# Attention's two query halves run as one stream of 28 key blocks, with a denominator tile for each half

**Profiler page.** How to read it: one execution, slowest core, us unless ns; L and a number is a source line. 1 busy time by engine, 2 the same in 40 slices (tenths; PEclk the granted TensorE clock), 3 DMA queues, 4 the chain that set the end, 5 groups by cost and what they waited for, 6 DMA issues and landing times.

```text
span 2991.6 us, 42171 instructions; the slowest of 8 cores (2952.2 to 2991.6 us)
## 1 busy us (share of the span) xinstructions
PE 2354.6 (79%) x15032; PEld 1382.4 (46%) x15032; DVE 1097.9 (37%) x1960; ACT 1044.7 (35%) x1819; POOL 465.7 (16%) x528
## 2 busy tenths in 40 slices
PE   1389977877877778598999958866889999796865
PEld 1235433333333333243444436644667676564643
DVE  3536651454655555421111662211213222221211
ACT  4134521565666666511010313212324332331321
POOL 1000000000000000000000012313232424132311
PEclk9577887877989998699999978988989999998988
DMA  9989997999998896889986678998989898999996
GB/s 223 168 153 182 182 142 122 116 123 122 126 120 118 121 122 87 109 118 144 152 118 112 203 196 207 191 221 183 204 190 223 192 230 194 173 169 175 158 173 114
DMA packets 97401, 476.99 MB, mean 159 GB/s; under 512 B 40408, under 2 KB 40664, under 8 KB 58992
## 3 DMA queue, kind: packets, MB, share of 16 engines
q0 software_dynamic: 84160, 429.05, 84.4%
q1 hardware_dynamic: 13040, 45.26, 5.8%
HBM read 880.89 MB, written 161.60 MB: 348 GB/s over the span
## 4 chain that ended last, share of the span: by engine, by line
DMA 40%; PE 36%; ACT 9%; issue 6%; DVE 6%; POOL 1%; another core or an unknown queue 1%; DVEq 0%; ACTq 0%; POOLq 0%; SPq 0%
DMA D_out<-big 22%; PE ps L467 14%; PE ps L1249 5%; DMA big<-D_w_ada 4%; PE ps L2228 4%; DMA big<-D_w_up_e 4%; DMA big<-D_w_pab 4%; PE ps L1834 4%; ACT big L2259 2%; DMA big<-D_xs,big 2%; DMA big<-D_x_ctx 1%; PE ps L1527 1%; PE ps L1530 1%; DMA big<-D_w_head 1%; PE ps L1546 1%
## 5 line engine op out<-in xcount | busy, mean ns | idle before, releaser
L2228 PE MATMUL ps<-big 128*128 128x256 bf16 x4992 | 599.2, 284 | 128.3 <-DVE big L2288 59.7
L467 PE MATMUL ps<-big 128*128 128x512 bf16 (+2 forms) x2752 | 622.3, 387 | 39.0 <-DMA big<-D_w_pab 23.9
L2228 PEld LDWEIGHTS ps<-big 128*128 128x128 bf16 x4992 | 503.5, 101 | 228.1 <-issue 148.0
L2259 ACT ACTIVATE big<-ps,big 128x256 bf16<-128x256 bf16 x624 | 288.4, 599 | 428.6 <-PE ps L2208 428.6
L467 PEld LDWEIGHTS ps<-big 128*128 128x128 bf16 (+1 forms) x2752 | 266.4, 101 | 368.5 <-issue 133.2
L2288 DVE SCALAR_TENSOR_TENSOR big<-ps,big 128x512 f32<-128x512 f32 x312 | 222.2, 747 | 342.3 <-DMA D_out<-big 251.9
L1249 PE MATMUL ps<-big 128*128 128x512 bf16 x1024 | 280.2, 413 | 22.8 <-DMA big<-D_w_head 22.0
L2242 PE MATMUL ps<-big 128*128 128x512 bf16 x1248 | 287.5, 386 | 10.5 <-ACT big L2259 6.4
L2281 DVE TENSOR_TENSOR big<-ps,big 128x512 bf16<-128x512 f32 x78 | 53.8, 692 | 559.1 <-PE ps L2228 444.9
L2162 POOL DMA_INDIRECT D_out<-big x78 | 125.2, 1605 | 641.8 <-DVE big L2288 450.8
L2242 PEld LDWEIGHTS ps<-big 128*128 128x128 bf16 x1248 | 120.9, 100 | 160.7 <-issue 33.5
(11 more groups left out here) (316 smaller groups left out, 2453.6 us busy)
## 6 DMA issues: line engine op xcount, KB each, us to landing
big<-D_w_down_e POOLq DMA_DIRECT2D x22, 2048.0 KB
big<-D_w_gate_e POOLq DMA_DIRECT2D x21, 2048.0 KB
big<-D_w_up_e POOLq DMA_DIRECT2D x21, 2048.0 KB
big<-D_w_ada POOLq DMA_DIRECT2D x14, 2048.0 KB, 28.1
D_bf_up<-D_w_up_e POOLq DMA_DIRECT2D x11, 2048.0 KB, 52.2
D_bf_gate<-D_w_gate_e POOLq DMA_DIRECT2D x11, 2048.0 KB, 70.8
big<-D_bf_up POOLq DMA_DIRECT2D x11, 2048.0 KB
big<-D_bf_gate POOLq DMA_DIRECT2D x11, 2048.0 KB
```

The costliest lines, as they stand in the source:

```text
L467: i = pe.matmul(bank(b)[0:m, 0:n], w[:, kc, m0:m0 + m], rhs[:, kc, t0:t0 + n], start=(kc == 0), stop=(kc == nk - 1))
L2228: i = pe.matmul(bank(b)[:, h * CAP:(h + 1) * CAP], w[:, kc, fc * 128:(fc + 1) * 128], xgT[s % 2][:, kc, :], start=(kc == 0), stop=(kc == K ...
L2259: i = a.activation(xgT[s % 2][:, kc, :], pb[:, c * CAP:(c + 1) * CAP], AF.Identity, bias=sh_m[:, kc:kc + 1], scale=gsc_m[:, kc:kc + 1])
```

**Timings so far.**

| what | before |
|---|---|
| median of the runs | 3010.19 us |
| the profiled execution | 2993.18 us, span 2991.6 us on core 3 |
| spans of the cores | 2952.2 to 2991.6 us, granted clock 0.877 to 0.896 |
| busy in the span | TensorE 79%, VectorE 37%, ScalarE 35% |
| 850 to 950 us (in the heads) | TensorE 75.43 us, ScalarE 67.94 us, VectorE 60.90 us of 100; DMA share 0.90 |
| DMA share, 545 to 650, 650 to 750 us | 1.00, 1.01 |
| DMA share, 1150 to 1240, 1240 to 1330, 1330 to 1540 us | 0.57, 0.86, 1.01 |

**Computes.**

```python
def mla_attention(cq, ckv, kpe, ...):
    ...                      # q, k: (B, S, 8 heads, 128 + 64), v: (B, S, 8, 128); q and k are normed, 64 columns rotated
    def attend(args):
        q_blk, blk = args
        s = jnp.einsum('bqhd,bkhd->bhqk', q_blk, k).astype(jnp.float32) * scale
        s = jnp.where(key_pos[None, :] <= q_pos[:, None], s, -jnp.inf)
        p = jax.nn.softmax(s, axis=-1).astype(v.dtype)
        return jnp.einsum('bhqk,bkhd->bqhd', p, v)
```

**Patch.** One stream of 28 blocks.

The loops over the halves and over the blocks of a half become one loop over a list of 28 blocks, so that the lag of three steps is drained once for a head and not twice: a head has 31 steps where it had 15 + 19 = 34. The scores of the second half follow those of the first at once. The first half's denominator is summed by TensorE in step 16, two steps after its last product with the values, and divided by VectorE in step 17; the second half's come in the last step, as before. There are two tiles `rd`, and the first half's denominator takes its bank of PSUM from the mLSTM's four and not from attention's four. The strings of turns are written anew for 31 steps: a head keeps 40 turns `p`; its first `m` comes after two steps of attention (one before), its second after five (three before), its third after twelve (eleven before). The operations, their shapes and their number stay.

```diff
-        rd = A.get(512, F32)
+        rd = [A.get(512, F32) for _ in range(2)]
...
-        SCORE_TURNS = " tp t m tp tp tp tt  tp tp t m tp tp tp tt  tp tp t tp tp tp ttt tp tp t tp tp tp ttt"
+        SCORE_TURNS = " t tp tp m tp tt  tp tp t tp m tp tp  tp tp t tp tp tp tt tp tp t tp tp tp ttt"
...
-            turns = "tpm" + SCORE_TURNS + (CHUNK_TURNS + "tpmm" + SCORE_TURNS) * (H - 1) + LAST_TURNS
+            turns = "tptpm" + SCORE_TURNS + (CHUNK_TURNS + "tptpmm" + SCORE_TURNS) * (H - 1) + LAST_TURNS
...
+        STREAM = [(tg, i) for tg in range(2) for i in range(len(KBS[tg]))]
+        SUMMED = [len(KBS[0]) + LAG + 1, len(STREAM) + LAG - 1]
+        DIVIDED = [SUMMED[0] + 1, SUMMED[1]]
...
-                for tg in range(2):
-                    kbs = KBS[tg]
-                    nb = None
-                    pend = []
-                    for i in range(len(kbs) + LAG):
...
-                        if i == len(kbs) + LAG - 1:
-                            give_back(t_banks, nb, ("v_at", "oa", hh, tg))
-                            db = bank_of(pe, t_banks)
-                            pe.wait_ge(*W("v_at", "sum", hh, tg, len(kbs) - 1))
-                            pe.matmul(bank(db), ones_f, rd).then_inc(*I("pe_at", "d", hh, tg))
...
+                nb = [None, None]
+                pend = []
+                for step in range(len(STREAM) + LAG):
+                    if step < len(STREAM):
+                        tg, i = STREAM[step]
...
+                        b = bank_of(pe, t_banks)
...
+                    if step >= LAG:
+                        tg, i, kb, jd, slot = pend.pop(0)
+                        if i == 0:
+                            nb[tg] = bank_of(pe, t_banks, True)
+                        pe.wait_ge(*W("a_at", "p", hh, tg, i))
...
+                        if i == len(KBS[tg]) - 1:
+                            give_back(t_banks, nb[tg], ("v_at", "oa", hh, tg))
+                    if step in SUMMED:
+                        tg = SUMMED.index(step)
+                        db = bank_of(pe, t_banks if tg else m_banks)
+                        pe.wait_ge(*W("v_at", "sum", hh, tg, len(KBS[tg]) - 1))
+                        pe.matmul(bank(db), ones_f, rd[tg]).then_inc(*I("pe_at", "d", hh, tg))
...
+                    if step in SUMMED:
+                        tg = SUMMED.index(step)
+                        nb, db = pe_bank["nd", hh, tg]
+                        a.wait_ge(*W("pe_at", "d", hh, tg))
+                        a.activation(rd[tg], bank(db), AF.Ln).then_inc(*I("a_at", "lnd", hh, tg))
+                        a.wait_ge(*W("a_at", "lnd", hh, tg))
+                        a.activation(rd[tg], rd[tg], AF.Exp, scale=-1.0).then_inc(*I("a_at", "rd", hh, tg))
...
+                    if step in DIVIDED:
+                        tg = DIVIDED.index(step)
+                        nb, db = pe_bank["nd", hh, tg]
+                        v.wait_ge(*W("a_at", "rd", hh, tg))
+                        v.tensor_tensor(oaT[:, hh, tg * 512:(tg + 1) * 512], bank(nb), rd[tg], ALU.mult).then_inc(*I("v_at", "oa", hh, tg))
```

More of the change, by code:

```diff
@@ L1512, in attention_pe @@
                 give_back(t_banks, kb_ss, ("v_at", "kss", hh))
-                for tg in range(2):
-                    kbs = KBS[tg]
-                    nb = None
-                    pend = []
-                    for i in range(len(kbs) + LAG):
[L1518 to L1541, removed]
-                        if i == len(kbs) + LAG - 1:
-                            give_back(t_banks, nb, ("v_at", "oa", hh, tg))
-                            db = bank_of(pe, t_banks)
-                            pe.wait_ge(*W("v_at", "sum", hh, tg, len(kbs) - 1))
-                            pe.matmul(bank(db), ones_f, rd).then_inc(*I("pe_at", "d", hh, tg))
-                            emptied[db] = ("a_at", "lnd", hh, tg)
-                            pe_bank["nd", hh, tg] = nb, db
-                        yield
@@ new lines, in attention_pe @@
+                nb = [None, None]
[3 more added lines that the diff above has]
+                        tg, i = STREAM[step]
+                        kb = KBS[tg][i]
+                        jd = max(0, kb - 8 - 4 * tg)
+                        ks = slice(kb * 128, (kb + 1) * 128)
+                        qs = slice(tg * 512 + jd * 128, (tg + 1) * 512)
+                        if i == 0:
+                            pe.wait_ge(*W("v_at", "q", hh, tg))
+                            pe.wait_ge(*W("a_at", "v", hh, 3))
+                        b = bank_of(pe, t_banks)
+                        pe.matmul(bank(b)[:, jd * 128:512], knT[:, ks], qnT[:, qs], start=True, stop=False)
+                        if kb - 8 - 4 * tg >= 0:
+                            pe.matmul(bank(b)[:, jd * 128:(jd + 1) * 128], ident_b, maskA, start=False, stop=False)
+                        pe.matmul(bank(b)[:, jd * 128:512], krT[:, ks], qrT[:, qs], start=False, stop=True).then_inc(*I("pe_at", "s", hh, tg, i))
+                        emptied[b] = ("a_at", "p", hh, tg, i)
+                        pe_bank["s", hh, tg, i] = b
+                        pend.append((tg, i, kb, jd, n % 4))
+                        n += 1
+                    if step >= LAG:
+                        tg, i, kb, jd, slot = pend.pop(0)
+                        if i == 0:
+                            nb[tg] = bank_of(pe, t_banks, True)
+                        pe.wait_ge(*W("a_at", "p", hh, tg, i))
+                        cs = slice(jd * 128, 512)
+                        pe.matmul(bank(nb[tg])[:, cs], Vh[:, kb, :], pT[slot][:, cs], start=(i == 0), stop=(i == len(KBS[tg]) - 1)).then_inc(*I("pe_at", "o", hh, tg, i))
+                        if i == len(KBS[tg]) - 1:
[5 more added lines that the diff above has]
+                        pe.matmul(bank(db), ones_f, rd[tg]).then_inc(*I("pe_at", "d", hh, tg))
+                        emptied[db] = ("a_at", "lnd", hh, tg)
+                        pe_bank["nd", hh, tg] = nb[tg], db
+                    yield
@@ L1608, in attention_act @@
                     yield
[L1609 to L1629, removed]
@@ new lines, in attention_act @@
+                for step in range(len(STREAM) + LAG):
+                    if step < len(STREAM):
+                        tg, i = STREAM[step]
+                        kb = KBS[tg][i]
+                        cs = slice(max(0, kb - 8 - 4 * tg) * 128, 512)
+                        a.wait_ge(*W("pe_at", "s", hh, tg, i))
+                        if n >= 4:
+                            h4, t4, i4 = order[n - 4]
+                            a.wait_ge(*W("pe_at", "o", h4, t4, i4))
+                            a.wait_ge(*W("v_at", "sum", h4, t4, i4))
+                        a.activation(pT[n % 4][:, cs], bank(pe_bank["s", hh, tg, i])[:, cs], AF.Exp, scale=rk[:, kb:kb + 1]).then_inc(*I("a_at", "p", hh, tg, i))
+                        n += 1
+                    if step in SUMMED:
[5 more added lines that the diff above has]
+                        a.activation(rd[tg], rd[tg], AF.Exp, scale=-1.0).then_inc(*I("a_at", "rd", hh, tg))
+                    yield
@@ L1661, in attention_dve @@
                     yield
[L1662 to L1673, removed]
-                            else:
[L1675 to L1684, removed]
@@ new lines, in attention_dve @@
+                for step in range(len(STREAM) + LAG):
+                    if 1 <= step <= len(STREAM):
+                        tg, i = STREAM[step - 1]
+                        kb = KBS[tg][i]
+                        cs = slice(max(0, kb - 8 - 4 * tg) * 128, 512)
+                        x = pT[n % 4][:, cs]
+                        n += 1
+                        v.wait_ge(*W("a_at", "p", hh, tg, i))
+                        if i == 0:
+                            if hh:
+                                v.wait_ge(*W("v_at", "oa", hh - 1, tg))
+                            v.tensor_scalar(rd[tg], x, flag, None, ALU.mult).then_inc(*I("v_at", "sum", hh, tg, 0))
+                        else:
+                            v.wait_ge(*W("v_at", "sum", hh, tg, i - 1))
+                            if kb < 8:
+                                v.scalar_tensor_tensor(rd[tg], x, flag, rd[tg], ALU.mult, ALU.add).then_inc(*I("v_at", "sum", hh, tg, i))
+                            else:
+                                v.tensor_tensor(rd[tg][:, cs], rd[tg][:, cs], x, ALU.add).then_inc(*I("v_at", "sum", hh, tg, i))
+                    if step in DIVIDED:
[3 more added lines that the diff above has]
+                        v.tensor_tensor(oaT[:, hh, tg * 512:(tg + 1) * 512], bank(nb), rd[tg], ALU.mult).then_inc(*I("v_at", "oa", hh, tg))
+                    yield
```

**Outcome.** The kernel now needs 1.3% less time.

The changed kernel takes 2968.62 us (median) where the one before, in the runs beside it, takes 3007.43: a ratio of 0.9874, with a 95% interval of 0.9827 to 0.992. Two of its six runs, 3070.57 and 3092.49 us, were slow ones, in which the cores of one die show a granted clock of 0.78 to 0.82 and not 0.89 to 0.91, and ratios here compare runs without such a die. Both profiled executions were on core 3, with spans of 2991.6 and 2966.6 us.

What follows compares the result with a forecast made beforehand. TensorE was taken to set the heads stage's pace, idle about a quarter of the time. Savings of 1.5 to 2 and 1.3 us, about 3 a head, over six heads plus a fuller pipeline: about 22 us, giving 2988 us (2950 to 3014).

Steps and rivals of the forecast that it cites:

- The case held likeliest, within 1%: Whole kernel: the changed time stays within 1% of the time before, chance 0.61.
- The forecast gain of 22 us: Whole kernel: six heads at 3 us each, 18 us, with a little from a fuller pipeline, about 22 us.
- shorter waits: Last six heads: TensorE waits less for other engines, about 3 us a head, 18 us together.
- a fuller pipeline: Heads stage: a little more gain, taking 18 us to about 22 us.
- The stand at the end of the first half would fall from 5.2 to 3 or 4 us: Each head: second-half work fills TensorE's 5.2 us of waits; a new bank wait of 3 to 4 us appears.
- The foreseen wait for the bank: Step 17's scores wait for the first half's result bank, held by ScalarE passes, queued sums and division: 3 to 4 us.
- the 1.5 to 2 us that the join was to bring: End of a first half: of 5.2 us of TensorE waits, some 1.5 to 2 us a head go.
- a way to lose: Step 17: VectorE lags, the wait grows to 8 us and cools TensorE's clock; 2 us lost a head, about 3026 us.
- 3 us a head of waits: Each head: 1.5 to 2 us at the first half's end plus 1.3 us at the second mLSTM turn.
- The second mLSTM turn's wait would halve: mLSTM's second turn, with one more step and projection turn ahead: its 2.7 us wait a head halves, saving 1.3 us.
- The first two heads would pay nothing: First two heads: TensorE meets head-weight loads, 22.0 us in two waits, DMA full; gains there are mostly waited away.
- The later stages would move forward whole: Stages behind the heads: they ask for most weights when the heads are done, so they move forward with it.

**Why the prediction was right in direction and range, and for the most part by another way than forecast.**

The main cause, first. The changed kernel is faster because TensorE runs more of the heads stage at 2.4 GHz. In the last six heads, which went from 516.2 to 492.3 us, its waits fell by 5.3 us only (131.3 to 126.0), while the time in which it works on the same 2071 matmuls fell by 18.6 us (384.9 to 366.3), at a granted clock of 0.93 and not 0.87. The means of the 8 cores say the same: waits 130.9 to 125.7 us, work 387.4 to 366.4. Before, at the end of a first half, TensorE stood, that is waited, 1.82 and 3.39 us with one matmul of 128 columns between, and then ran at half speed for several microseconds (the f32 matmul that sums the denominator took 2.04 us, against 1.02 after). With the kernel before left as it was, but 14 matmuls without a reader put into that stand, the work of these heads fell by 14.8 us and the kernel became 0.3% faster (0.9949 to 0.9991). With the mLSTM's turns moved as well and 27 such matmuls, these heads took 499.8 us, 16.4 of the 23.9 us, with no stream joined. "Whether your matmuls stay warm is determined by your loop nest", says the Trainium skill (TensorE: Matmul & The Clock Gate, "Loop structure matters more than you think"); the runs agree, with 0.87 and 0.93 for one set of matmuls in two orders.

- **Direction and range.** 2988 us were forecast, in a range of 2950 to 3014; 2968.62 were measured. The case held likeliest, within 1%, did not come by the median: the kernel is 1.3% faster, though the interval (0.8 to 1.7%) reaches into it. The forecast gain of 22 us is close to the 24 us of the last six heads, and that is luck: 18 us were to come from shorter waits, which gave 5.3, and 4 us from a fuller pipeline, for which no number stood.
- **The stand at the end of the first half would fall from 5.2 to 3 or 4 us: missed.** It is 5.0 us in the third head after the change, 1.40 + 1.25 us for exponentials and 2.36 us for the division. The foreseen wait for the bank came, at 2.36 us shorter than the 3 to 4 us forecast. The two waits ahead of it were not in the sum: VectorE alone was named as late, but the exponentials come late because ScalarE, too, has other work first: its part of the mLSTM's third turn (769.43 to 772.87 us), then that of a projection (773.91 to 776.04 us).
- **What the moved turns cost the attention was put at nothing.** With the stream joined and the mLSTM's turns left where they were, the attention's own waits (for exponentials, sums and the division) fell from 41.0 to 32.5 us in the last six heads, or 1.4 us a head, about the 1.5 to 2 us that the join was to bring. With the turns moved too they are 48.4 us, more than before the change; with the turns moved alone 58.6.
- **The stand's effect on the clock: the term that was left out.** The prediction named the clock only as a way to lose. It counted 3 us a head of waits; 4.0 us a head came, 0.9 of them waits and 3.1 faster work.
- **The second mLSTM turn's wait would halve: about right.** 2.6 us a head became 1.5 in the last six heads (15.7 to 8.9 us in all). TensorE's wait in the mLSTM's last turn of the head before (L1231) shrank likewise, from 23.2 to 16.5 us, which the prediction did not name. With the turns moved alone the work fell by 11.9 us, at a granted clock of 0.90 and not 0.87, but the stand at the half's end grew to 6.3 us, and the stretch gained 5.4 us only.
- **The joined stream.** Alone, with the old turns, it gives 12.8 us in the last six heads (15.9 in the mean of the 8 cores), and the turns alone 5.4 (9.1). The two steps of delay for the first half's sum are worth 6.3 us (5.4): taken back, these heads take 498.6 us and not 492.3.
- **The first two heads would pay nothing: right.** The granted clock rose there from 0.77 to 0.90 too, but TensorE then waited 34.9 and not 22.0 us for head weights, and went on in the third head at 747.55 us where it had at 747.56 (744.4 and 744.7 in the means of the 8 cores).
- **The later stages would move forward whole: right.** The projection stage began 23.9 us earlier and the stage behind it 25.9 us.

What stays open is the rest. The profiles account for some 25 us (spans of 2991.6 and 2966.6 us), the medians differ by 34 to 39 us. Both intervals reach down to about 24 us. The profiled execution before took 2993 us, below its median of 3007; part of the difference may be that, and it was not settled. Nor were the second tile `rd` and the bank taken from the mLSTM's four, which came with the joined stream, ever changed by themselves.

**What to carry to other kernels.**

A wait of TensorE costs its length and often the half speed behind it, so an order of work is judged by where the stands lie and what is between them, and not by their sum alone: here two orders with waits of 131 and 126 us were 24 us apart. When a profile shows matmuls of twice their usual length behind a wait, put work of another stream into the wait. Matmuls that serve nothing show first what the half speed alone costs there: here 14.8 us of work in six heads. Where a stage is held by a load, as the first two heads were, neither helps.

**What the runs showed that was not expected.**

- Matmuls that serve nothing made the kernel faster: 162 in the last six heads, 34.9 us, together with moved turns, gave a ratio of 0.9939 (0.9909 to 0.9969); the turns alone 0.9976 (0.9949 to 1.0003).
- Stands of about the same length are followed now by half speed and now by full speed. In the changed kernel with the sum two steps earlier TensorE stood 2.90 us at 848.72 us and then ran at full speed; in the kernel with the stream joined alone it stood 2.88 us at 845.77 us and ran at half speed soon after, at 846.89 us; in the changed kernel it stood only 2.31 us at 833.78 us and ran at half speed from 834.86 us.
- Read from one core each, two changes of order that gain 12.8 and 5.4 us alone gain 23.9 us together, which looks as if they helped each other. The means of the 8 cores, 15.9 and 9.1 us alone and 26.3 together, show hardly any of that: one core's profile can be off by some microseconds.
